# Two-layer transformer trunk on one core: norm weights multiplied ahead of the root, and three instead of four gate and up tiles made in halves

**Trace summary.** The page is one execution under the profiler, slowest core; times in us unless marked ns, Lnnn a source line. Parts: engine busy times, 40 slices in busy tenths (PEclk is TensorE's granted clock), DMA queues, the critical chain, the costliest instruction groups (busy, mean ns, idle before and its releaser), DMA issues.

```text
span 1083.6 us, 17591 instructions
## 1 busy us (share of the span) xinstructions
PE 1076.2 (99%) x6836; PEld 968.3 (89%) x6836; DVE 613.3 (57%) x1011; ACT 586.1 (54%) x1143; POOL 579.5 (53%) x450
## 2 busy tenths in 40 slices
PE   9999999999999999999999999999999999999997
PEld 7888788999999999888888888889999999988886
DVE  4376554888888884010344756458888888820103
ACT  6767784666555554221457568655665555531212
POOL 3534364567666665544444344655766666654440
PEclk9999999999999999999999999999999999999999
DMA  9423212424433434523253222232443343263212
GB/s 293 144 60 102 73 59 80 154 79 118 117 99 98 118 103 164 181 97 97 86 161 104 78 79 78 75 127 72 118 117 98 97 117 106 92 223 114 96 53 77
DMA packets 145335, 119.37 MB, mean 110 GB/s; under 512 B 3802, under 2 KB 120036, under 8 KB 145252
## 3 DMA queue, kind: packets, MB, share of 16 engines
q1 hardware_dynamic: 145236, 118.24, 34.9%
q10 hardware_dynamic: 16, 0.00, 0.0%
HBM read 111.94 MB, written 6.29 MB: 109 GB/s over the span
## 4 chain that ended last, share of the span: by engine, by line
PE 99%; ACT 0%; DMA 0%; DVE 0%; issue 0%; DVEq 0%; ACTq 0%
PE banks L603 30%; PE banks L605 30%; PE banks L604 30%; PE banks L668 2%; PE banks L696 2%; PE banks L612 1%; PE banks L681 1%; PE banks L873 1%; PE banks L707 1%; DMA x_rows<-in_x_dram 0%; PE banks L714 0%; ACT junk L1084 0%; PE banks L958 0%; DVE scratch L1500 0%; DVE x_rows L1534 0%
## 5 line engine op out<-in xcount | busy, mean ns | idle before, releaser
L534 POOL TENSOR_TENSOR w_lo<-raw,w_hi 128x512 fp32r<-128x512 f32 x204 | 264.7, 1322 | 292.2 <-ACT w_hi L1076 292.2
L552 POOL TENSOR_TENSOR w_lo<-raw,w_hi 128x512 fp32r<-128x512 f32 x200 | 261.2, 1316 | 141.1 <-ACT w_hi L1145 136.7
L603 PE MATMUL banks<-xg_hi,w_hi 128*128 128x256 f32 (+1 forms) x896 | 276.3, 308 | 0.0
L605 PE MATMUL banks<-xg_lo,w_hi 128*128 128x256 f32 (+1 forms) x896 | 274.2, 306 | 0.0
L604 PE MATMUL banks<-xg_hi,w_lo 128*128 128x256 f32 (+1 forms) x896 | 274.0, 306 | 0.0
L1076 ACT ACTIVATE w_hi<-raw 128x1024 fp32r<-128x1024 f32 x102 | 107.1, 1061 | 161.4 <-PE banks L605 151.5
L1145 ACT ACTIVATE w_hi<-raw 128x512 fp32r<-128x512 f32 x200 | 125.1, 630 | 114.9 <-DVE raw L1785 61.3
L605 PEld LDWEIGHTS banks<-xg_lo,w_hi 128*128 128x128 f32 x896 | 171.2, 191 | 7.8
L603 PEld LDWEIGHTS banks<-xg_hi,w_hi 128*128 128x128 f32 x896 | 171.2, 191 | 7.6
L604 PEld LDWEIGHTS banks<-xg_hi,w_lo 128*128 128x128 f32 x896 | 171.3, 191 | 6.9
L603 PE MATMUL banks<-w_hi,hid_hi 128*128 128x512 f32 x352 | 137.2, 390 | 0.0
(11 more groups left out here) (180 smaller groups left out, 1889.8 us busy)
## 6 DMA issues: line engine op xcount, KB each, us to landing
raw<-in_w_gate_up_dram SPq DMA_DIRECT2D x88, 512.0 KB, 4.1
raw<-in_w_down_dram SPq DMA_DIRECT2D x44, 512.0 KB, 3.5
raw<-in_w_in_dram SPq DMA_DIRECT2D x40, 512.0 KB, 3.7
raw<-in_w_out_dram SPq DMA_DIRECT2D x16, 512.0 KB, 3.5
x_spill<-x_rows SPq DMA_DIRECT2D x8, 512.0 KB, 4.9
x_rows<-x_spill SPq DMA_DIRECT2D x8, 512.0 KB, 5.1
x_rows<-in_x_dram SPq DMA_DIRECT2D x4, 512.0 KB, 7.2
out_dram<-x_rows SPq DMA_DIRECT2D x8, 256.0 KB, 2.0
```

The lines of the kernel that those rows point to most:

```text
L534: last = tt(lo[:, piece], raw_half(l, c, h)[:, piece], hi[:, piece].bitcast(F32), ALU.subtract)
L552: tt(lo, full, hi.bitcast(F32), ALU.subtract).then_inc(w_ready, 1)
L603: mm(o, stat[0], mov[0], start=first, stop=False)
L605: return mm(o, stat[0], mov[1], start=False, stop=last)
```

**Old kernel.**

| | us |
|---|---|
| time, median of 3 | 1085.51 (1085.47 to 1085.52) |
| profiled execution | 1085.77 |
| its span | 1083.6 |
| TensorE busy | 1076.2 (99%) |
| VectorE busy | 613.3 (57%) |
| ScalarE busy | 586.1 (54%) |
| GpSimd busy | 579.5 (53%) |

**Task.**

```python
for l in range(DEPTH):                       # DEPTH = 2, x: 512 tokens x 1024, float32
    h = rms_norm(x, pre_mix_g[l])
    z = h @ w_in[l]                          # gMLP and differential attention follow
    ...
    x = x + rms_norm(mix, post_mix_g[l])
    h = rms_norm(x, pre_ffn_g[l])            # x * 1/sqrt(mean(x^2) + eps) * g
    gate, up = split(h @ w_gate_up[l])       # 2 x 2816 columns
    y = (silu(gate) * up) @ w_down[l]
    x = x + rms_norm(y, post_ffn_g[l])
```

**Change tried.** Three things, all at the boundaries. A new `gain_row` on VectorE multiplies the row by the norm weights `gpre` as soon as the row's residual is there, and `norm_row` then scales the product in place by the reciprocal root: two operations on each half row where one did both. On ScalarE the last row's square and root of the branch come before the two high parts of the next weights. On TensorE the transposes of row 3 come one left half sooner, and the tile f = 1, j = 1 is made whole.

```diff
                 gate_up(l, 0, 0, left, False)
                 turn_rows(group, 2)
                 gate_up(l, 0, 1, left, False)
+                turn_rows(group, 3)
                 gate_up(l, 1, 0, left, False)
-                turn_rows(group, 3)
-                gate_up(l, 1, 1, left, False)
                 pe.wait_ge(xg_ready, 8 * group + 8)
-                for f in range(F0):
-                    gate_up(l, f, 0, right)
-                    gate_up(l, f, 1, right)
+                gate_up(l, 0, 0, right)
+                gate_up(l, 0, 1, right)
+                gate_up(l, 1, 0, right)
+                gate_up(l, 1, 1)
...
                     if r == 2:
                         xg_high(group, 0)
+                    root_of_branch(b, l, r)
                     if r == ST - 1:
                         both_high(*second)
-                    root_of_branch(b, l, r)
...
+            def gain_row(group, r):
+
+                for half in range(2):
+                    d = slice(half * HALF, (half + 1) * HALF)
+                    dve.wait_ge(x_ready, 8 * (group - 1) + 2 * r + half + 1)
+                    tt(xn[:, r % 2, d], x_rows[:, r, d], gpre[:, d], ALU.mult).then_inc(x_gained, 1)
+
...
                     else:
-                        if group == 0:
-                            dve.wait_ge(gain0_spread, 2 if half else 1)
-                        op = stt(xn[:, r % 2, d], x_rows[:, r, d], rs_x[:, r:r + 1],
-                                 gpre[:, d] if group else bank[3 + 4 * half][:, :], ALU.mult, ALU.mult)
+                        dve.wait_ge(x_gained, 8 * (group - 1) + 2 * r + half + 1)
+                        op = ts(xn[:, r % 2, d], xn[:, r % 2, d], rs_x[:, r:r + 1], None, ALU.mult)
                     op.then_inc(xn_ready, 1)
...
                     if r == 0:
                         dve.wait_ge(gpre_landed, 16 * group)
+                    gain_row(group, r)
                     norm_row(group, r)
```

More of the change, by code:

```diff
@@ L214, in trunk @@
         rs_x_ready = sem("rs_x_ready")
+        x_gained = sem("x_gained")
         xn_ready = sem("xn_ready")
@@ L1496, in norm_row @@
                         op = ts(xn[:, r % 2, d], x_rows[:, r, d], rs_x[:, r:r + 1], None, ALU.mult)
-                    else:
-                        if group == 0:
-                            dve.wait_ge(gain0_spread, 2 if half else 1)
-                        op = stt(xn[:, r % 2, d], x_rows[:, r, d], rs_x[:, r:r + 1],
-                                 gpre[:, d] if group else bank[3 + 4 * half][:, :], ALU.mult, ALU.mult)
+                    elif group == 0:
+                        dve.wait_ge(gain0_spread, 2 if half else 1)
+                        op = stt(xn[:, r % 2, d], x_rows[:, r, d], rs_x[:, r:r + 1], bank[3 + 4 * half][:, :],
+                                 ALU.mult, ALU.mult)
+                    else:
+                        dve.wait_ge(x_gained, 8 * (group - 1) + 2 * r + half + 1)
+                        op = ts(xn[:, r % 2, d], xn[:, r % 2, d], rs_x[:, r:r + 1], None, ALU.mult)
                     op.then_inc(xn_ready, 1)
```

**After the run.** The kernel needs nearly the same time, 0.46% more.

The changed kernel takes 1090.47 us (median of 6 runs, 1090.24 to 1090.64) against 1085.51 us (1085.42 to 1085.63): slower by 4.96 us, ratio 1.0046, 95% interval [1.0033, 1.0059]. Its profiled execution took 1090.38 us with a span of 1088.6 us.

A forecast was written before the change was run, and what follows sets the result against it. The prediction took TensorE to bound the kernel, at 99% of the span: 1085.5 - 0.65 saved by whole tiles + 2 x about 2.6 of waiting = 1090 us. It forecast 1090.0 us, range 1084.7 to 1093.8.

The forecast's parts named there:

- TensorE bounds the kernel and has no slack there: Whole kernel: 99% of the span in TensorE's matmuls and chain of waits, so its time at the feed-forward boundary counts, twice.
- A tile made whole saves 0.33 us a layer: Boundary into the feed-forward part: two half matmuls take 0.24 us, one whole 0.226; 24 pairs save 0.65 us in all.
- Four VectorE operations instead of two, all operands in SBUF, each held up by one GpSimd operation: Norms of rows 2 and 3: each operation waits out one GpSimd operation; row 2 near 202.5 us, row 3 near 208.
- Waiting of 2 to 4 us a layer, taken as 2.6: TensorE at each layer's boundary: rows 2 and 3 normed behind their transposes, entering the sum as 2 x about 2.6 us.
- Row 3's earlier transposes (the cover taken away) and the collisions: Feed-forward boundary: row 3's transposes come at 204.14 us, 2.88 us earlier; VectorE's four SBUF-only operations collide with GpSimd.
- ScalarE's earlier square gives 0.7 us: Row 3's norm at the boundary: ScalarE's square, made sooner, gives back about 0.7 us of the 2.88 us.
- The next boundary does not care: Next boundary after the feed-forward one: two gate tiles serve as cover, so it should lose nothing.

**Why the prediction was right.**

Forecast were 1090.0 us, by 0.65 us saved and about 2.6 us of new waiting in each of the two layers; 1090.47 us was measured, against 1085.51 before.

The main cause: VectorE's operations on the rows (blocks of 128 tokens that TensorE transposes once they are normed) and GpSimd's sums and subtractions hold each other up, one waiting for the rest of the other's operation. The change puts more VectorE operations into that stretch and asks for row 3 2.88 us sooner, and so rows 2 and 3 come 1.0 and 1.9 us late for their transposes, 5.8 us in both layers together. With these GpSimd operations cut to one column of each block or half (the rest of the sums and of the weights' low parts left out) and VectorE's and TensorE's programs unchanged, the kernel takes 1084.68 us (ratio to the kernel before 0.9992, interval [0.9982, 1.0001]): the waits and the whole loss are gone.

- **TensorE bounds the kernel and has no slack there:** right. The transposes' waits became time nearly one for one: 5.8 us of waits less 0.65 us saved are 5.1 us, against 4.96 measured.
- **A tile made whole saves 0.33 us a layer:** right. With no waits (GpSimd nearly silent) the stretch from the first gate matmul to the first block product was 25.9 us instead of 26.2, and the span 0.7 us shorter.
- **Four VectorE operations instead of two, all operands in SBUF, each held up by one GpSimd operation:** right in kind, a little too dark. Row 2's operations took 2.38 and 2.75 us for two half rows each, against 1.28 and 0.88 when GpSimd was silent; but the first of the four got in ahead of GpSimd (0.68 us), and row 3's scalings came after GpSimd had finished. So row 2 was ready at 201.54 us (forecast 202.5) and row 3 at 207.15 (near 208). The Trainium skill, page "SBUF — State Buffer", section "Who interferes with whom", has this as a rule: a VectorE operation with two SBUF inputs contends with a GpSimd operation that reads SBUF, and so does a scaling in its two-port mode, over a shared port pair that it calls an exclusive lock. The traces agree: a half row's multiplication took 0.68 us alone and 1.78 beside a GpSimd sum that itself went from 1.28 to 1.75, and a scaling 0.48 alone and 1.33 to 1.50 beside GpSimd.
- **Waiting of 2 to 4 us a layer, taken as 2.6:** right, 2.9, but that it came so near is in part luck. The forecast times of rows 2 and 3 by themselves would have given about 3.6 us (an estimate: TensorE resumed 0.5 us after row 3 was ready, so with row 3 at 208 near 208.5 us, where without waiting it would have been 204.9); 2.6 was chosen from the range and not worked out from them.
- **Row 3's earlier transposes (the cover taken away) and the collisions:** the prediction set them side by side without prices of their own, and the runs gave them. With the norm in one operation again, and TensorE's new order and ScalarE's earlier square kept, the kernel took 1088.38 us (+2.7); with the norm's split into two operations and the earlier square kept and TensorE's old order back, 1087.33 us (+1.7). In these runs taking the cover away costs more than the split. In the kernel before, row 3 was ready at 206.14 us and its transposes began at 207.02, 0.9 us later (VectorE and TensorE there):

```profile
203.88 2.26 DVE L1500 SCALAR_TENSOR_TENSOR scratch<-x_rows,rs_x,gpre 128x512 f32<-128x512 f32 x2
...
207.02 1.04 PE L612 MATMUL banks<-ident,scratch 128*128 128x128 f32 x8
```

So there were 0.9 us to spare, and 2.88 were taken. Even the old single operation collides: with the new order it took 3.07 and 2.23 us for two half rows that take 1.41 unhindered. Without that, row 3 would have been ready near 203.6 us (an estimate: 206.05 less 1.66 and 0.82), before 204.1, when its transposes could begin; the new order with the single operation beside a silent GpSimd was not run.
- **ScalarE's earlier square gives 0.7 us:** wrong, though the sum did not use it as a term. The square started 0.98 us sooner, at 197.53 us, but VectorE, which needs its result, was on row 2 until 201.46 us; with the norm in one operation it was there at 199.89, as in the kernel before.
- **The next boundary does not care:** right. The transposes of the four rows at the start of layer 1, from 537.89, 544.22, 553.28 and 559.64 us, have no wait in the trace.

**What to carry to other kernels.**

Before splitting an operation to start a part of it sooner, read what the neighbouring engine does in that very stretch: here the two parts took 2.38 and 2.75 us beside GpSimd and 1.28 and 0.88 without it. Compare one line's shortest with its longest duration before counting on the median (in the kernel before, a scaling of 128x128 elements took 0.27 us at the least and 1.33 at the most). Where an engine at 58% busy feeds one at 99%, what counts is the moment at which the fed engine's fixed order asks for the result: here 0.33 us of TensorE work a layer was bought with 2.88 us of cover, and the norm behind it then came 1.6 us late even without the split. A theory that names one part of a change as the larger is best tested with each part alone and with the suspected cause removed under both: here the new order without the split cost 2.7 us, the split without the new order 1.7, and with GpSimd nearly silent both together cost nothing.

**What the runs showed of the hardware.**

In the stretch of row 2 a GpSimd run without pause and a run of VectorE operations on SBUF alternate one by one (timelines of VectorE and GpSimd in the changed kernel):

```profile
196.90 1.78 DVE L1494 TENSOR_TENSOR scratch<-x_rows,gpre 128x512 f32<-128x512 f32 x1
198.09 1.75 POOL L584 TENSOR_TENSOR attnT<-xg_hi,xg_lo 128x512 f32<-128x512 f32 x1
198.79 1.33 DVE L1511 TENSOR_SCALAR scratch<-scratch,rs_x 128x512 f32<-128x512 f32 x1
199.80 2.87 POOL L535 TENSOR_TENSOR w_lo<-raw,w_hi 128x512 fp32r<-128x512 f32 x2
200.04 1.50 DVE L1511 TENSOR_SCALAR scratch<-scratch,rs_x 128x512 f32<-128x512 f32 x1
```

All scalings of this kernel in one line (count, ns min/median/max, first and last start):

```profile
L1511 DVE TENSOR_SCALAR scratch<-scratch,rs_x x24: 475/486/1495, 184.0 to 743.6; 128x512 f32<-128x512 f32 x24
```

VectorE's operation here lasts until GpSimd's running one has ended, and 0.55 us (multiplication) or 0.28 us (scaling) more: 1.33 to 1.50 us for a scaling of 0.48, 1.78 for a multiplication of 0.68. GpSimd's own go from 1.28 to 1.45 us beside a scaling and to 1.67 to 1.75 beside a multiplication.

What decided it here was where the inputs stand. With the product of row and norm weights kept in PSUM the multiplication of two SBUF sources still collided (up to 1.79 us), while the scaling with its source in PSUM never did (0.740 to 0.752); the kernel took 1090.21 us. But that scaling costs 0.74 us where the one from SBUF takes 0.475 at best, so leaving the collision behind has a price of 0.27 us for each half row wherever GpSimd would have been idle.
